# Order of weight splits, convolutions and four small operations in a two-block model kernel

### What is the reference?

```python
mixed = jnp.sum(gates * up, axis=2)          # three gated branches
h = h + mixed @ w_out[l]
h = h + conv_glu_ffn(rms_norm(h, norm_ffn[l]), ffn_up[l], ffn_conv[l], ffn_down[l])

def conv_glu_ffn(x, w_up, w_conv, w_down):   # d_ff = 2816
    u = causal_dwconv(x @ w_up, w_conv)      # 3 taps along the tokens
    gate, up = jnp.split(u, 2, axis=-1)
    return (jax.nn.silu(gate) * up) @ w_down
...
# second block, each layer
hdn = rms_norm_2(x, norm_w, RMS_EPS)
u = hdn @ w_in
lam = jnp.exp(jnp.sum(lq1 * lk1)) - jnp.exp(jnp.sum(lq2 * lk2)) + lam_init
```

### What was edited?

In up units 1 to 4 of both layers of the first block, the newest tap (ScalarE) and the two older taps (VectorE) move out of the unit, to behind the rounding and the split of the slab three units on, which is the one that stood next in the list. The low part of the last quarter of the mixed branches moves behind the split that follows the last branch unit. In the second block, the product of the constant vectors for lambda moves from behind the third unit to the head of the stage, in both layers; in its first layer two of the four squares move from the head of the stage into the first unit, behind the scaling of the second half of the input.

```diff
--- before.py
+++ after.py
@@ -49,6 +49,7 @@
            + [("out", i) for i in range(4)])
 LAG_DOWN = 2
 NARROW_UP = 4
+CONV_LATER = (1, 2, 3, 4)
 
 
 def ffn_units():
@@ -460,9 +461,12 @@
     amid(("gc", 2), ("gn", 1))
     put(("gc", 2), ("gn", 2))
     amid(("br2", 1), ("mix", 0))
+    put(("br2", 1), ("mix_low", 0))
     amid(("out", 2), ("x_ffn", 0), ("x_ffn", 1))
     put(("out", 3), ("root_table", 0), ("square", 0), ("square", 1), ("norm", 1))
     amid(("up", 0), ("x_ffn", 2), ("x_ffn", 3), ("begin", UA["up", 1]), ("spread", 1))
+    for j in CONV_LATER:
+        put(("up", j), ROUND_NEXT, SPLIT_NEXT, ("conv_up", j))
     put(("up", FT - 1), ROUND_NEXT, ("ffn", FT), ("ffn", FT + 1))
     put(("down", FT // 2 - 2), ("root_table", 0))
     amid(("down", FT // 2 - 1), ("x_next", 0), ("x_next", 1))
@@ -492,6 +496,7 @@
                 put(UNITS_B[host + n], ("turn_late", 8 * kind))
     mid = {("v", 0): [("x_turn", 2), ("x_turn", 3)], ("v", 1): [("norm", 0)]}
     if first:
+        mid["v", 0] += [("square", 2), ("square", 3)]
         mid["out", 3] = [("x_next", 0), ("x_next", 1)]
     put(("v", 2), ("lam", 0))
     put(("V", 1), ("silu", 0))
@@ -510,9 +515,7 @@
     put(("out", 0), ("merge", 2))
     put(("out", 1), ("merge", 3))
     put(("out", 2), ("root_table", 0))
-    lead = lead_steps(False)
-    if first:
-        lead[lead.index(("split", 1)):] = [("square", 2), ("square", 3), ("split", 1)]
+    lead = [("lam_product", 0)] + lead_steps(False)
     return woven(UNITS_B, False, lead, after, mid, not first, behind_mid=[("v", 0)])
 
 
@@ -765,10 +768,14 @@
                 made(core, eng, rows, UA["up", j])
                 rest = core.wide[rows[UA["up", j]][4][0][0]][:].rearrange("p (j n t) -> p j n t", j=2, n=2)[:, :, 1]
                 act(core.a(REST_ + 2 * (j % 2), 2), rest, ACT.Copy, sem("rest_copied"))
-            eng.wait_ge(*sem("up_scaled").next(eng))
-            for half in range(2):
-                act(core.a(CV_ + 2 * (j % 2) + half)[:, 0], core.a(UP_ + 2 * (j % 2) + half)[:, 0], ACT.Identity,
-                    sem("newest_tap") if half else None, scale=vec[:, VA["conv"] + 4 * FT + half * FT + j:][:, 0:1])
+            if j not in CONV_LATER:
+                conv_up(j)
+
+    def conv_up(j):
+        eng.wait_ge(*sem("up_scaled").next(eng))
+        for half in range(2):
+            act(core.a(CV_ + 2 * (j % 2) + half)[:, 0], core.a(UP_ + 2 * (j % 2) + half)[:, 0], ACT.Identity,
+                sem("newest_tap") if half else None, scale=vec[:, VA["conv"] + 4 * FT + half * FT + j:][:, 0:1])
 
     def unit(u):
         kind, i, _, _, banks = rows[u]
@@ -977,7 +984,7 @@
...
     eng.wait_ge(*sem("inverses_in").upto(16 * 8))
 
 
@@ -1192,16 +1199,19 @@
         if j >= 2:
             i = j - 2
             low(8 + i % 8, 1, core.a(HID_ + i % 4), "hidden_high", "hidden_low")
-        if j < FT:
-            eng.wait_ge(*sem("newest_tap").next(eng))
-            for half in range(2):
-                out, src = core.a(CV_ + 2 * (j % 2) + half)[:, 0], core.a(UP_ + 2 * (j % 2) + half)[:, 0]
-                for tap in (1, 0):
-                    lag = 2 - tap
-                    line.settled()
-                    did(stt(out=out[:, lag:T], in0=src[:, 0:T - lag], scalar=col("conv", 2 * FT * tap + half * FT + j),
-                            in1=out[:, lag:T], op0=ALU.mult, op1=ALU.add))
-            line.tell(sem("convolved"))
+        if j < FT and j not in CONV_LATER:
+            conv_up(j)
+
+    def conv_up(j):
+        eng.wait_ge(*sem("newest_tap").next(eng))
+        for half in range(2):
+            out, src = core.a(CV_ + 2 * (j % 2) + half)[:, 0], core.a(UP_ + 2 * (j % 2) + half)[:, 0]
+            for tap in (1, 0):
+                lag = 2 - tap
+                line.settled()
+                did(stt(out=out[:, lag:T], in0=src[:, 0:T - lag], scalar=col("conv", 2 * FT * tap + half * FT + j),
+                        in1=out[:, lag:T], op0=ALU.mult, op1=ALU.add))
+        line.tell(sem("convolved"))
 
     def rotate(dst, src, cos, sin, spare, emptied_=None, done=None):
 
@@ -1258,7 +1268,7 @@
                 if g:
                     line.settled()
                     did(tt(flat(core, GA_ + at, 2), flat(core, GA_ + at, 2), src, ALU.add), sem("summed"))
-                if g == 2 and (i or k):
+                if g == 2 and i + k == 1:
                     for at_ in ((0, 2) if i == 0 else (at,)):
                         low(8 + at_, 2, core.a(GA_ + at_, 2), "mix_high", "mix_ready")
         elif kind == "out":
@@ -1270,6 +1280,9 @@
                 did(tt(res, bank[b][:], res, ALU.add), sem(f"dve_emptied{b}"))
         elif kind == "up":
             ffn(i)
+
+    def mix_low(_):
+        low(14, 2, core.a(GA_ + 6, 2), "mix_high", "mix_ready")
 
     def ki_turn(_):
         b, spare = rows[UA["ki", 0]][4][0][0], flat(core, AROPE_, 2)
@@ -1457,7 +1470,7 @@
                                split=dve_split(core, line, FIRST_SLAB[stage]), split_half=dve_split_half(core, line), scaled=scaled, x_turn=scaled,
...
 
 
 def state_at(c):
@@ -2504,10 +2517,11 @@
                 did(ts(tables[:, n, m], core.const(name, 32, CB)[:, 16 * m:16 * m + 16], token_scale(core, m), None, ALU.mult))
         line.settled()
 
-    def lam(_):
-
+    def lam_product(_):
         q = core.gains[:, GN["lam"] + 4 * layer:][:, 0:4].rearrange("p (n two) -> p n two", two=2)
         did(tt(core.small[:, 14:16].unsqueeze(2), q[:, :, 0:1], q[:, :, 1:2], ALU.mult), sem("lam_products"))
+
+    def lam(_):
         eng.wait_ge(*sem("act_emptied6").upto(1))
         did(tt(core.small[:, LAM_:LAM_ + 1], core.small[:, 13:14], core.small[:, 12:13], ALU.subtract))
         line.settled()
@@ -2646,7 +2660,7 @@
             sem("dve_emptied7"))
         line.tell(sem("merged_low"))
 
...
```

More of the change, by code:

```diff
@@ L979, in scalar_a @@
                                kk_square=kk_square, kk_root=kk_root, tok=tok, blocks_out=blocks_out, blocks_in=blocks_in, solve=solve,
-                               scan_rhs=scan_rhs, scan_sa=scan_sa, scan_y=scan_y, gn=gn, ffn=ffn))
+                               scan_rhs=scan_rhs, scan_sa=scan_sa, scan_y=scan_y, gn=gn, ffn=ffn, conv_up=conv_up))
     eng.wait_ge(*sem("inverses_in").upto(16 * 8))
@@ L1459, in vector_a @@
                                norm_x=lambda _: normed("norm"), lows=lambda _: lows(8), x_ffn=x_ffn, unit=unit, ki_turn=ki_turn, isc=isc, topk=topk, scores=scores, pv=pv, post=post,
-                               decay=decay, kk_sum=kk_sum, kk_inverse=kk_inverse, kk_scale=kk_scale, blend=blend, blended=blended, keys=keys, mask=mask, solve=solve, scan_y=scan_y, gn=gn, ffn=ffn))
+                               decay=decay, kk_sum=kk_sum, kk_inverse=kk_inverse, kk_scale=kk_scale, blend=blend, blended=blended, keys=keys, mask=mask, solve=solve, scan_y=scan_y, gn=gn, ffn=ffn, conv_up=conv_up, mix_low=mix_low))
 def state_at(c):
@@ L2647, in merge @@
         line.tell(sem("merged_low"))
-    walk(SCHEDULE[stage], dict(add=dve_add(core, line, stage), split=dve_split(core, line, FIRST_SLAB[stage]), scaled=scaled, x_turn=scaled, norm=norm, lam=lam, unit=unit,
+    walk(SCHEDULE[stage], dict(add=dve_add(core, line, stage), split=dve_split(core, line, FIRST_SLAB[stage]), scaled=scaled, x_turn=scaled, norm=norm, lam_product=lam_product, lam=lam, unit=unit,
                        scores=scores, combine=combine, pv=pv, rms=rms, y=y, post=post, merge=merge))
```

### What does the profiler show before the change?

How to read it: one execution, slowest core, us unless ns; L and a number is a source line. 1 busy time by engine, 2 the same in 40 slices (tenths; PEclk the granted TensorE clock), 3 DMA queues, 4 the chain that set the end, 5 groups by cost and what they waited for, 6 DMA issues and landing times.

```text
span 1666.0 us, 27389 instructions
## 1 busy us (share of the span) xinstructions
PE 1638.2 (98%) x11188; PEld 1417.4 (85%) x11188; DVE 1190.0 (71%) x1668; ACT 971.5 (58%) x1484; POOL 191.3 (11%) x197
## 2 busy tenths in 40 slices
PE   7999999999999999999999999999999999999998
PEld 5999999888888999998988877778888887788886
DVE  6878555699888975448798884766766657667655
ACT  6674625565557575335565565665774546657743
POOL 0673500000000845300000000000000000000000
PEclk9999999999999999999999999999999999999999
DMA  7443533555445434534455445344445554344452
GB/s 263 165 165 106 168 113 117 177 177 202 177 173 200 156 124 134 165 103 173 145 207 202 177 171 200 134 151 161 144 154 189 175 202 152 130 174 143 142 195 76
DMA packets 48620, 270.11 MB, mean 162 GB/s; under 512 B 13616, under 2 KB 14512, under 8 KB 16752
## 3 DMA queue, kind: packets, MB, share of 16 engines
q1 hardware_dynamic: 38304, 265.22, 45.6%
q10 hardware_dynamic: 9424, 2.10, 0.7%
q0 software_dynamic: 768, 1.05, 0.2%
HBM read 266.51 MB, written 1.84 MB: 161 GB/s over the span
## 4 chain that ended last, share of the span: by engine, by line
PE 78%; DVE 10%; ACT 3%; POOL 3%; issue 2%; DMA 2%; ACTq 1%; SPq 0%; DVEq 0%
PE bank L2712 10%; PE bank L2714 10%; PE bank L2713 10%; PE bank L1613 7%; PE bank L1555 5%; PE bank L1556 5%; PE bank L1557 5%; DVE w_low L1017 4%; PE bank L1615 3%; PE bank L1716 3%; PE bank L1718 3%; PE bank L1717 3%; DVE arena L1202 2%; PE bank L2742 2%; ACT w_high L605 1%
## 5 line engine op out<-in xcount | busy, mean ns | idle before, releaser
L1017 DVE TENSOR_TENSOR w_low<-slab,w_high 128x2048 fp32r<-128x2048 f32 x249 | 576.9, 2327 | 207.6 <-ACT w_high L605 200.7
L605 ACT ACTIVATE w_high<-slab 128x2048 fp32r<-128x2048 f32 x249 | 470.4, 1897 | 117.3 <-PE bank L2714 70.0
L1555 PE MATMUL bank<-act,w_high 128*128 128x256 f32 (+1 forms) x1136 | 329.7, 290 | 0.5 <-DVE act L1132 0.5
L1556 PE MATMUL bank<-act,w_high 128*128 128x256 f32 (+1 forms) x1136 | 321.8, 283 | 0.0
L1557 PE MATMUL bank<-act,w_low 128*128 128x256 f32 (+1 forms) x1136 | 321.6, 283 | 0.0
L2712 PE MATMUL bank<-w_high,act 128*128 128x512 f32 x768 | 305.6, 398 | 0.8 <-DVE act L2479 0.6
L2714 PE MATMUL bank<-w_low,act 128*128 128x512 f32 x768 | 299.7, 390 | 0.0
L2713 PE MATMUL bank<-w_high,act 128*128 128x512 f32 x768 | 299.0, 389 | 0.0
L1555 PEld LDWEIGHTS bank<-act,w_high 128*128 128x128 f32 (+1 forms) x1136 | 216.6, 191 | 9.5 <-issue 5.6
L1556 PEld LDWEIGHTS bank<-act,w_high 128*128 128x128 f32 (+1 forms) x1136 | 216.8, 191 | 1.1 <-issue 0.7
L1557 PEld LDWEIGHTS bank<-act,w_low 128*128 128x128 f32 (+1 forms) x1136 | 216.7, 191 | 0.2
(11 more groups left out here) (268 smaller groups left out, 2134.0 us busy)
## 6 DMA issues: line engine op xcount, KB each, us to landing
slab<-stream_a SPq DMA_DIRECT2D x143, 1024.0 KB, 4.9
slab<-stream_b SPq DMA_DIRECT2D x104, 1024.0 KB, 4.9
arena<-x_t SPq DMA_DIRECT2D x4, 256.0 KB, 6.9
slab<-stream_a ACTq DMA_DIRECT2D x2, 512.0 KB, 6.4
residual<-x_tok SPq DMA_DIRECT2D x1, 1024.0 KB, 12.1
lora_weights<-lora SPq DMA_DIRECT2D x2, 512.0 KB, 9.1
lora_weights<-final_rows SPq DMA_DIRECT2D x2, 512.0 KB, 5.7
d_inverse<-arena POOLq DMA_DIRECT2D x2, 256.0 KB, 5.2
```

The lines of the kernel that those rows point to most:

```text
L605: line.did(eng.activation(core.wh[u % PARTS][:, 0:SLAB_WIDTH[u]], core.slab[u % SLABS][:, 0:SLAB_WIDTH[u]], ACT.Copy), core.sem("slab_high"))
L1017: line.did(line.eng.tensor_tensor(core.wl[u % PARTS][:, 0:SLAB_WIDTH[u]], core.slab[u % SLABS][:, 0:SLAB_WIDTH[u]], core.wh[u % PARTS][:, ...
L1555: eng.matmul(out, wh, xh, start=first, stop=False, skip_group_check=True)
L1556: eng.matmul(out, wh, xl, start=False, stop=False, skip_group_check=True)
```

### What were the times without the change?

| | us |
|---|---|
| median of 3 runs (1666.34 to 1668.66) | 1668.05 |
| the profiled execution's own time | 1667.76 |
| its span | 1666.0 |
| TensorE busy | 1638.2 (98%) |
| VectorE busy | 1190.0 (71%) |
| ScalarE busy | 971.5 (58%) |
| GpSimd busy | 191.3 (11%) |

### Did it help?

The kernel needs nearly the same time, 0.48% more.

| | before | after |
|---|---|---|
| median of 6 runs, us | 1668.28 (1666.34 to 1668.66) | 1675.08 (1674.45 to 1677.23) |
| ratio, 95% interval | | 1.0048 (1.0038 to 1.0058) |
| the profiled execution's own time, its span | 1667.76, 1666.0 | 1674.45, 1672.6 |
| TensorE waiting for low parts before up units, two layers | 2.5 | 10.1 |

By this ratio the kernel is 0.48% slower (6.3 to 9.7 us); the medians differ by 6.8 us, or 0.41%.

A forecast was written before the change was run, and what follows sets the result against it. TensorE was taken to bound the kernel nearly everywhere, with VectorE setting the pace in the first up units of each first-block layer. The sum was 1668 + 8 - 2.9, about 1673 us, range 1664.5 to 1677.5.

The forecast's parts named there:

- The loop on VectorE and ScalarE, 4 us a layer: First block's early up units: silu, hidden copy, rounding, split and convolution in series, 7.1 us against 6.11; 1 us lost in each of four periods.
- That moving four splits forward does not bring up 7's split forward: First block: the split of up 7's slab still stands behind all six convolutions, and TensorE waits there.
- plus 8 us for two layers: First block: the 4 us lost in a layer reach the end, adding 8 us for two layers.
- The lambda product, 1.7 us: Second block: the lambda product no longer holds TensorE for 1.7 us, a gain.
- The two squares, 0.5 us: Second block: the two moved squares may give 0.5 us by an earlier input.
- The split behind the last mix, 0.7 us: Behind the last mix: the split comes early enough to save the 0.7 us of two TensorE waits.

### Why was the prediction right in direction, and what it left out?

The prediction gave 1673 us and slower; measured were 1675.08 us against 1668.28 before. The main cause of the slowdown is that in up units 1 to 4 the convolution was put behind the rounding and split of a later slab, and that on ScalarE this rounding stands behind silu, which needs the convolution before. Work that ran side by side came in series with VectorE, the engine that set the pace there, and TensorE ended up waiting 4.5 us before up 7 in each layer. With the convolutions' move alone the kernel took 1678.94 us, 11.5 us more than the kernel before beside it (1667.46); with the other moves alone it took 1663.36 us, 4.1 us less. With the whole change, but with the rounding and the copy of the second partial sum taken ahead of silu on ScalarE, it took 1662.90 us, 4.6 us less, where the whole change had taken 6.8 us more than the kernel before beside it.

The page of the Trainium skill "TensorE: Matmul & The Clock Gate" says, in its section "Architectural detail: the array is 16× 32×32, not 1× 128×128", that "ACT/DVE are strict FIFO". This trace agrees: ScalarE stood idle for 3.76 us ahead of silu (335.66 to 339.42), with only the copy of a hidden unit between silu and the rounding in its program, and did not take the rounding first, though TensorE had done its last product with the rounding's buffer at 334.85.

Point by point:

- **The loop on VectorE and ScalarE, 4 us a layer: right, in mechanism and size.** The forecast added up silu, the hidden copy, the rounding, the split and the convolution, now in series, to about 7.1 us from one convolution to the next, against 6.11 before; between the convolutions of units 1, 2 and 3 7.10 was measured. It took 1 us for each of four periods; VectorE's idle stretches are 0.90, 0.91, 1.41 and 1.40 us, 4.6 us in all, and two shorter waits for the newest tap, which the forecast had not counted (0.46 us in unit 1 and 0.31 us in unit 4), went away, which leaves 3.9 us. From the scaling of up 0 to TensorE's start on up 7 it is 38.21 us before (322.16 to 360.37) and 42.13 us after (320.50 to 362.63), 3.9 us later; the second layer has 38.22 and 42.14.
- **That moving four splits forward does not bring up 7's split forward: right.** The forecast said that this split keeps all six convolutions ahead of it on VectorE and that TensorE waits there. It does: 4.53 and 4.54 us in the two layers. Even with the rounding and the copy ahead of silu on ScalarE, TensorE's waits for low parts in both layers were 2.2 us against 2.5.
- **What the wait does to TensorE's clock: left out, and the largest miss.** The step that failed is the sum's "plus 8 us for two layers", which took a microsecond of wait for a microsecond of time. After 4.5 us of idleness TensorE did the first part of up 7 at half its clock. The windows view of the kernel after shows it in the second layer (columns: the stretch, its length, busy time and instructions of TensorE, its weight loads, VectorE, ScalarE, GpSimd, the granted clock, DMA share and GB/s):

```profile
845.00:846.00 1.00, 0.60 (x4) 0.28 (x2) 0.90 (x3) 1.00 (x3) 0.00 (x0) 1.00 0.00 0
846.00:847.00 1.00, 0.00 (x0) 0.00 (x0) 0.93 (x3) 1.00 (x1) 0.00 (x0) 1.00 0.00 0
847.00:848.00 1.00, 0.00 (x0) 0.00 (x0) 0.82 (x3) 1.00 (x2) 0.00 (x0) 0.78 0.00 0
848.00:849.00 1.00, 0.00 (x0) 0.00 (x0) 1.00 (x1) 1.00 (x1) 0.00 (x0) 0.50 0.00 0
...
853.00:854.00 1.00, 1.00 (x5) 0.80 (x4) 0.87 (x2) 0.36 (x1) 0.00 (x0) 0.50 1.00 426
854.00:855.00 1.00, 1.00 (x7) 0.92 (x6) 0.90 (x3) 1.00 (x3) 0.00 (x0) 0.80 1.06 410
855.00:856.00 1.00, 1.00 (x9) 0.87 (x8) 0.93 (x3) 1.00 (x1) 0.00 (x0) 1.00 1.02 393
```

  Here the granted clock went to 0.50 (1.2 of 2.4 GHz) while TensorE stood still and came back some 4 us after it resumed at 850.13; in the first layer it fell just after TensorE resumed (last section). Up 7 took 7.28 and 7.60 us in the two layers against 5.65 and 5.66 before, 3.6 us more in all. With 18 useless products put into each wait the clock stayed at 1.00, and the two layers took 3.4 us less up to the unit behind up 7; the kernel took 1671.54 us, 4.1 us above the kernel before beside it instead of 6.8. The page of the Trainium skill "TensorE: Matmul & The Clock Gate" says, in its section "Part 1: The HAM clock gate", that the throttled state is the default and that activity releases it; the trace agrees, with the clock back at 1.00 some 4 us behind resumed work. The 1.0 us wait before up 7 in the kernel before left the clock at 1.00.
- **The lambda product, 1.7 us: right, and a little too small.** The forecast was that TensorE's recorded wait of 1.7 us goes. It is gone, and from the head of the second block to its second layer (the load of ScalarE's root table, 976.65 to 1314.44 before, 985.01 to 1321.09 after) the kernel takes 1.7 us less. That is the sum of this move and the next. Around the lambda product TensorE's timeline reads, before and then after:

```profile
1003.13 0.39 PE L2714 MATMUL bank<-w_low,act 128*128 128x512 f32 x1
1005.20 0.38 PE L2721 MATMUL bank<-small,constants 128*128 128x2 f32 x2 [1.68 <-DVE small L2510]
1005.44 0.48 PE L2712 MATMUL bank<-w_high,act 128*128 128x512 f32 x1
```

```profile
1011.79 0.39 PE L2728 MATMUL bank<-w_low,act 128*128 128x512 f32 x1
1012.01 0.28 PE L2735 MATMUL bank<-small,constants 128*128 128x2 f32 x2
1012.15 0.48 PE L2726 MATMUL bank<-w_high,act 128*128 128x512 f32 x1
```

  From the first of these rows to the third it is 2.31 us before and 0.36 after, so this move gives 1.95 us.
- **The two squares, 0.5 us: wrong, a loss of 0.2 to 0.3 us.** The forecast was a gain by an earlier input. The input came earlier, and TensorE's waits for it fell from 0.6 to 0.2 us. But the squares now stand ahead of the rounding on ScalarE, and the copy that empties a bank comes 0.5 us later in the stage (22.95 us behind the root table before, 23.41 after), so that TensorE waits 0.6 us for that bank. At the last product ahead of the lambda product TensorE is 0.30 us later in the stage than before (26.48 us behind the root table, 1003.13, and 26.78, 1011.79); 0.07 us of that is there ahead of the squares, in TensorE's first wait of the stage. The squares' move was not run by itself; its cost is read from these rows. The step had asked only what the squares delayed before, not what they would stand ahead of.
- **The split behind the last mix, 0.7 us: right, and too small.** The forecast was that two recorded waits go. The gain is 1.2 us: in the first layer the way from a split ahead of the mix to the scaling of up 0 is 0.6 us shorter (277.54 to 322.16 before, 276.50 to 320.50 after), and in the second as much (760.87 to 805.48, 763.99 to 807.99).

Worked out, 7.8 us of later starts (3.9 in each layer) and 3.6 us of clock, less 1.2 us at the mix and 1.7 us in the second block, make 8.5 us, where the forecast's sum was 5.1; the medians differ by 6.8 us, and the interval of the ratio reaches from 6.3 to 9.7. The profiled executions differ by 6.6 us, of which a wait for a small transfer through memory takes 1.6 us in the other direction (2.3 us before, 0.7 after). That wait changes from execution to execution (the last section), and whether the change has a share in it was not tried. So it is partly luck that 1673 came within about 2 us of the measured time with 3.6 us of clock left out.

### What carries over to other kernels?

When a step is moved on two engines at once, follow the loop through both programs: an operation that was in a shadow comes into series when the one it follows now needs the other engine's last result. Bringing work forward helps only if it is ahead of the operation that the bottleneck waits for; here that was the one split that kept all convolutions ahead of it. A wait of several microseconds on TensorE can cost more than its length, because work behind it can run at half clock: here waits of 4.5 us cost 1.6 and 1.9 us on top. Waits of 1.0 us, or the long wait filled with useless products, left the clock at 1.00 here.

### What did the hardware show beside that?

- The clock did not fall at the same distance from TensorE's last work in both layers. TensorE's last busy time before the wait ended at 358.1 us in the first and 845.6 us in the second; the granted clock left 1.00 in the microsecond from 362 (0.94 there, TensorE resuming at 362.63) and in the one from 847 (0.78 there, TensorE resuming at 850.13). It was on its way back in the microsecond from 366 (0.86) and in the one from 854 (0.80). The first layer lost 1.6 us and the second 1.9 us for the same 4.5 us wait.
- A short wait can cost more than the profile records. Before the change TensorE's timeline at the first `out` unit's end reads:

```profile
293.47 0.39 PE L1718 MATMUL bank<-w_low,act 128*128 128x512 f32 x1
294.19 0.50 PE L1716 MATMUL bank<-w_high,act 128*128 128x512 f32 x1 [0.33 <-DVE w_low L1017]
294.52 0.39 PE L1717 MATMUL bank<-w_high,act 128*128 128x512 f32 x1
294.75 0.39 PE L1718 MATMUL bank<-w_low,act 128*128 128x512 f32 x1
```

  From start to start two matmuls are 0.23 us apart; around the wait they are 0.72 and 0.33. The 0.33 us recorded cost 0.59 us, which is the 0.6 us that each layer gained at the mix.
- TensorE's wait for the inverses that go out to memory and come back was 2.3 us in all in the profiled execution before, 0.7 after, 0.7 with the other moves alone, 1.4 with the rounding and the copy ahead of silu, 1.6 with the convolutions' move alone and 4.0 with TensorE kept busy. A difference of a microsecond or two between two of these profiles says nothing until this row is taken out.
